# First loads issued by code that all cores share, ahead of the branch on the core's role

## The edit

A class `Begin` allocates the raw ring, the first x tile's buffer and the gains once for all roles, and issues their first loads behind the register loads and ahead of the comparison. The first x tile is read from an input of its own, `x_first`, that the host lays out in the order of the buffer; the small constants are two more columns of the gains' input. A dummy exponential on ScalarE stands there too. The roles' prologue goes on with weight block 2. Later stages take their ring and some scratch from the shared buffers.

```diff
+class Begin:
+    def __init__(self, nc, dram, ctx):
+        self.raw = ctx.enter_context(nc.sbuf_tensor("raw", [P, 4, 512], F32))
+        self.x = ctx.enter_context(nc.sbuf_tensor("x_first", [P, (2 + STREAMS) * KVL], F32))
+        self.raw_loaded = [ctx.enter_context(nc.semaphore(f"raw_loaded{j}")) for j in range(4)]
+        self.xT_loaded = [ctx.enter_context(nc.semaphore(f"xT_loaded{j}")) for j in range(2)]
+        self.items = 2
+        warm, zeroed = ctx.enter_context(nc.sbuf_tensor("warm", [P, 2], F32)), ctx.enter_context(nc.semaphore("zeroed"))
+        nc.vector.memset(warm[:, 0:1], 0.0).then_inc(zeroed, 1)
+        nc.scalar.wait_ge(zeroed, 1)
+        nc.scalar.activation(warm[:, 1:2], warm[:, 0:1], ACT.Exp)
+        self.gains = ctx.enter_context(nc.sbuf_tensor("first_gains", [P, KC + 2], F32))
+        self.gains_loaded = ctx.enter_context(nc.semaphore("first_gains_loaded"))
+        nc.sync.dma_start(self.x[:, 0:D], dram["x_first"]).then_inc(self.xT_loaded[0], 16)
+        nc.sync.dma_start(self.gains[:], dram["norm_a"]).then_inc(self.gains_loaded, 16)
+        for n in range(self.items):
+            nc.sync.dma_start(self.raw[:, n, :], dram["w_in_a"][n * P:(n + 1) * P, :]).then_inc(self.raw_loaded[n], 16)
 
 def build_all(nc, dram):
     number = nc.values_load(dram["core"], ...)
+    with ExitStack() as ctx:
+        build_roles(nc, dram, Begin(nc, dram, ctx), number)
 
             def prologue():
-                load_xT(0)
-                sp.dma_start(ga[:], dram["norm_a"]).then_inc(ga_loaded, 16)
-                sp.dma_start(consts["small"][:], dram["small"]).then_inc(ga_loaded, 16)
-                for n in range(4):
+                for n in range(begin.items, 4):
                     load_item(n)
                 load_xT(1)
                 load_xin(0)

-            xraw = late.latents[:, 0:2 * D].rearrange("p (a k n) -> p a k n", a=2, k=KC)
+            xraw = begin.x[:, 0:2 * D].rearrange("p (a k n) -> p a k n", a=2, k=KC)
-        raw = sb("a_raw", [P, 4, 512])
-        ga = sb("a_ga", [P, KC])
+        raw = begin.raw
+        ga = begin.gains

-            act.wait_ge(ga_loaded, 32)
+            act.wait_ge(ga_loaded, 16)

+    first = arrays["xT"][:, begins:begins + P].reshape(KC, P, P).transpose(1, 0, 2).reshape(P, D)
+    arrays = {**arrays, "x_first": np.ascontiguousarray(first)}
```

More of the change, by code:

```diff
@@ L148, in place, with layer_a_heads @@
         self.gate = by_row(0, 384), by_row(self.w_at, 384)
-def layer_a_heads(nc, dram, signals, kept, spent, role, late_store, x1_rows, wide, xin, og, o_stored, o_loaded, load_heads, ident, consts):
+def layer_a_heads(nc, dram, begin, signals, kept, spent, role, late_store, x1_rows, wide, xin, og, o_stored, o_loaded, load_heads, ident, consts):
     N = len(role.tiles)
@@ L203, in layer_a_heads @@
         gate = sb("a_gate", [P, 3, P])
-        junk = sb("a_junk", [P, KVL])
+        junk = begin.x[:, 2 * D:2 * D + KVL]
         cs = sb("a_cs", [P, N, 96])
@@ L225, in layer_a_heads @@
         turn_loaded = sem("a_turn_loaded")
-        raw_loaded = [sem(f"a_raw_loaded{j}") for j in range(4)]
+        raw_loaded = begin.raw_loaded
         vc_loaded = sem("a_vc_loaded")
@@ L239, in layer_a_heads @@
         squared, cchain, coef_ready, og_ready = sem("a_squared"), sem("a_cchain"), sem("a_coef_ready"), sem("a_og_ready")
-        xT_loaded, xin_loaded = ([sem(f"a_{n}_loaded{j}") for j in range(2)] for n in ("xT", "xin"))
+        xT_loaded, xin_loaded = begin.xT_loaded, [sem(f"a_xin_loaded{j}") for j in range(2)]
         x_hi, x_lo, xsquared, xms, r_ready, cs_ready = (sem(f"a_{n}") for n in
                                                         ("x_hi", "x_lo", "xsquared", "xms", "r_ready", "cs_ready"))
-        masks_loaded, masks_ready, ga_loaded = sem("a_masks_loaded"), sem("a_masks_ready"), sem("a_ga_loaded")
+        masks_loaded, masks_ready, ga_loaded = sem("a_masks_loaded"), sem("a_masks_ready"), begin.gains_loaded
         if late:
@@ L247, in layer_a_heads @@
             kpe, gckv = late.kpe, roped[:, 0, :]
-            x_ssq, x_ms, x_rms = sb("o_ssq", [P, N, 2]), sb("o_ms", [P, N]), sb("o_rms", [P, N])
-            d_ssq, d_ms, d_rms = (sb(f"d_{n}", [P, N]) for n in ("ssq", "ms", "rms"))
+            spare = begin.x[:, 2 * D + KVL:2 * D + KVL + 5 * N].rearrange("p (a n) -> p a n", n=N)
+            x_ssq, (x_ms, x_rms, d_ssq, d_ms, d_rms) = sb("o_ssq", [P, N, 2]), (spare[:, j, :] for j in range(5))
             x1_loaded, x1_stored = ([where(f"o_{n}{j}") for j in range(2)] for n, where in (("x1_loaded", sem), ("x1_stored", kept)))
@@ L739, in square_latent @@
                 wait(act, dk_squared, p)
-                act.activation(junk[:], ops[:, 0:KVL], ACT.Square, scale=KVL ** -0.5, accum_out=d_ssq[:, p:p + 1]).then_inc(dk_squared, 1)
+                act.activation(junk, ops[:, 0:KVL], ACT.Square, scale=KVL ** -0.5, accum_out=d_ssq[:, p:p + 1]).then_inc(dk_squared, 1)
             def out_projection():
@@ L1030, in _ @@
             split_x(0)
-            dve.wait_ge(ga_loaded, 32)
+            dve.wait_ge(ga_loaded, 16)
             for n in range(ITEMS):
@@ L1110, in out_projection @@
                 latent_factor(N - 1)
-            pool.wait_ge(ga_loaded, 32)
+            pool.wait_ge(ga_loaded, 16)
             token_factor(0)
@@ L1117, in layer_a_heads, with out_projection @@
     return [(x1_stored[j], 16 * x1_count(N - 1, j)) for j in range(2)] + [(latent_stored, 32 * len(role.own))] if late else []
-def out_projection(nc, dram, signals, name, tiles, R, heads, fetched, x, w, wide, whole, split_before, kept, xT_next, after, gain, ident, consts):
+def out_projection(nc, dram, begin, signals, name, tiles, R, heads, fetched, x, w, wide, whole, split_before, kept, xT_next, after, gain, ident, consts):
     N = len(tiles)
@@ L1148, in out_projection @@
             items += [((ah[:, k, 0:n], al[:, k, 0:n]), aw[k * P:(k + 1) * P, :], n, again[:, 0, k:k + 1]) for k in range(KC)]
-        raw = sb("raw", [P, 4, 512]) if whole is None else None
+        raw = begin.raw
         oin, o_loaded, load_heads = fetched if heads is None else (None, None, None)
@@ L1152, in out_projection @@
         oTh, oTl = (sb(n, [P, min(N, 2), KC, P], F32R) for n in ("oTh", "oTl"))
-        gt = sb("gt", [P, D]) if gain is not None else None
+        gt = None
+        if gain is not None:
+            gt = sb("gt", [P, D])[:] if whole is None else raw[:, 0:2, :].rearrange("p a n -> p (a n)")
         ssq, ms, rms = sb("ssq", [P, N, 2]), sb("ms", [P, N]), sb("rms", [P, N])
@@ L1222, in _ @@
             if gain is not None:
-                sp.dma_start(gt[:], gain).then_inc(g_loaded, 16)
+                sp.dma_start(gt, gain).then_inc(g_loaded, 16)
             if after is not None:
@@ L1382, in _, with project_own @@
                 lo("x", N - 1)
-def project_own(nc, dram, signals, spent, role, late, pending, queries_up, cqT, gate, consts, ident):
+def project_own(nc, dram, begin, signals, spent, role, late, pending, queries_up, cqT, gate, consts, ident):
     OWN, R = len(role.own), role.rows
@@ L1406, in project_own @@
              (sb("wh3", [P, KC, 256], F32R), sb("wl3", [P, KC, 256], F32R))]
-        raw = sb("raw", [P, 4, 384])
+        raw = begin.raw
         junk = sb("junk", [P, QL])
@@ L1540, in _, with project_b @@
                 pool.tensor_tensor(rms[0:R, m:m + 1], ms[0:R, m:m + 1], consts["mhalf"][0:R, :], ALU.pow).then_inc(r_ready, 1)
-def project_b(nc, dram, signals, spent, role, queries_up, xT, first, gains, latents, cs, cqT, gate, consts, ident):
+def project_b(nc, dram, begin, signals, spent, role, queries_up, xT, first, gains, latents, cs, cqT, gate, consts, ident):
     ckv, kpe = latents
@@ L1753, in _, with prepare_latent @@
                 pool.tensor_tensor(rms[0:count, m:m + 1], ms[0:count, m:m + 1], consts["mhalf"][0:count, :], ALU.pow).then_inc(r_ready, 1)
-def prepare_latent(nc, dram, signals, role, ahead, latents, cqT, weights, queries, keys, ident, consts):
+def prepare_latent(nc, dram, begin, signals, role, ahead, latents, cqT, weights, queries, keys, ident, consts):
     ckv, kpe = latents
@@ L1780, in prepare_latent @@
         ukh, ukl = sb("ukh", [P, HEADS, KVL], F32R), sb("ukl", [P, HEADS, KVL], F32R)
-        ukraw = sb("ukraw", [P, 2, 1024])
+        ukraw = begin.raw[:].rearrange("p (a b) n -> p a (b n)", a=2)
         kdup = sb("kdup", [P, DEEP, 2, P], F32R)
-        qn, qlat = raw[:, 0, 0:HEADS * P], ukraw[:].rearrange("p a n -> p (a n)")
+        qn, qlat = raw[:, 0, 0:HEADS * P], begin.raw[:].rearrange("p a n -> p (a n)")
         qnh, qnl = sb("qnh", [P, HEADS, R], F32R), sb("qnl", [P, HEADS, R], F32R)
@@ L1786, in prepare_latent @@
         cache = sb("cache", [P, 2, 512]) if role.sample else None
-        cs = sb("cs", [P, OWN, 96])
+        cs = sb("cs", [P, OWN, 96]) if role.sample else begin.x[:, 8 * KVL:8 * KVL + OWN * 96].rearrange("p (t n) -> p t n", n=96)
```

(45 more changed lines are left out.)

## What the kernel has to compute

```python
# layer 0, differential attention, per head of 8
h = rmsnorm(x, norm_a)
q, k, v, g = split(h @ w_in_a)            # 1024 -> 4 * 1024
q, k = rope(q), rope(k)
a = softmax(q0 @ k0.T) - lam * softmax(q1 @ k1.T)   # masked by chunks of 64
x = x + (rmsnorm(a @ v, subln) * 0.8 * silu(g)) @ w_out_a
# shared latent keys and values
ckv, kpe = rmsnorm(kv_a[:256]), rope(kv_a[256:])    # kv_a = rmsnorm(x) @ w_dkv
# layer 1, latent attention over ckv, kpe, with a silu gate
x = x + (attend(q_latent, ckv, kpe) * silu(g)) @ w_out_b
y = rmsnorm(x, norm_f)                    # y, k, v, ckv, kpe are returned
```

## The kernel as it stood

| | before |
|---|---|
| median of 3 runs | 849.79 us (847.87 to 850.07) |
| the profiled execution's own time | 849.03 us |
| its span (first to last instruction, slowest core) | 847.2 us |
| spans of cores 0 to 7 | 665.0, 700.3, 815.9, 805.1, 847.2, 842.6, 841.3, 847.2 us |
| TensorE matmuls busy | 768.2 us (91% of the span) |
| VectorE, ScalarE busy | 512.6 us (61%), 454.1 us (54%) |
| DMA queue of the loads, share of 16 engines | 23.9% |
| mean granted TensorE clock, core 7 | 0.967 |

### Profiler output for the unedited kernel

One profiled execution on the slowest core, in us unless ns is written; L12 is line 12 of the kernel. 1 busy time (PEld: TensorE's weight loads), 2 busy tenths in 40 slices (PEclk: granted clock), 3 DMA queues, 4 the chain that ended last, 5 costly groups with the idle time before them and its releaser, 6 DMA issues. The chain is left out here.

```text
span 847.2 us, 12663 instructions; the slowest of 8 cores (665.0 to 847.2 us)
## 1 busy us (share of the span) xinstructions
PE 768.2 (91%) x4004; PEld 626.3 (74%) x4004; DVE 512.6 (61%) x1249; ACT 454.1 (54%) x1299; POOL 256.4 (30%) x530
## 2 busy tenths in 40 slices
PE   1699999999999999999999999997899999666786
PEld 1477888888888888888888888886778888534563
DVE  1478757767767776776776776776533433246614
ACT  2577666656665665665665665565423322146523
POOL 0245344434444434434433434442100110100000
PEclk9899999999999999999999999999999999878899
DMA  4852111111111111111111111221632220175501
GB/s 118 254 177 98 51 32 47 39 35 45 50 35 48 32 42 44 48 38 33 47 41 44 43 40 36 72 60 62 219 114 69 73 90 1 49 255 145 193 0 38
DMA packets 54492, 62.62 MB, mean 74 GB/s; under 512 B 5968, under 2 KB 38736, under 8 KB 54416
## 3 DMA queue, kind: packets, MB, share of 16 engines
q1 hardware_dynamic: 54416, 61.71, 23.9%
HBM read 55.63 MB, written 6.06 MB: 73 GB/s over the span
## 5 line engine op out<-in xcount | busy, mean ns | idle before, releaser
L112 PE MATMUL core_a_pj<-core_wide_h,core_a_store 128*128 128x512 f32 x576 | 241.1, 419 | 18.9 <-DVE core_wide_l L865 18.2
L113 PE MATMUL core_a_pj<-core_wide_l,core_a_store 128*128 128x512 f32 x576 | 230.0, 399 | 0.0
L114 PE MATMUL core_a_pj<-core_wide_h,core_a_store 128*128 128x512 f32 x576 | 229.7, 399 | 0.0
L112 PEld LDWEIGHTS core_a_pj<-core_wide_h,core_a_store 128*128 128x128 f32 x576 | 110.2, 191 | 39.7 <-issue 18.1
L791 ACT ACTIVATE core_a_p<-core_a_sc,core_a_nmax 128x256 f32<-128x256 f32 (+7 forms) x128 | 94.7, 741 | 73.1 <-DVE core_a_nmax L963 69.6
L114 PEld LDWEIGHTS core_a_pj<-core_wide_h,core_a_store 128*128 128x128 f32 x576 | 109.9, 191 | 26.6
L113 PEld LDWEIGHTS core_a_pj<-core_wide_l,core_a_store 128*128 128x128 f32 x576 | 110.2, 191 | 20.4
L1070 POOL TENSOR_TENSOR core_a_roped<-core_a_xcos,core_a_xsin 128x128 f32<-128x128 f32 x128 | 83.1, 669 | 74.9 <-DVE core_a_xsin L1012 74.9
L777 ACT ACTIVATE core_a_aT<-core_a_tr 128x512 f32<-128x512 f32 (+2 forms) x96 | 47.2, 492 | 108.3 <-PE core_a_tr L544 108.3
L963 DVE TENSOR_REDUCE core_a_nmax<-core_a_sc 128x1 f32<-128x256 f32 (+7 forms) x128 | 97.0, 758 | 4.4
L559 PE MATMUL core_a_o<-core_a_v,core_a_aT 128*128 128x128 f32 x576 | 76.3, 278 | 0.5 <-ACT core_a_aT L777 0.4
(11 more groups left out here) (218 smaller groups left out, 1317.9 us busy)
## 6 DMA issues: line engine op xcount, KB each, us to landing
core_a_raw<-in_w_in_a SPq DMA_DIRECT2D x64, 256.0 KB, 2.8
core_ckv<-in_xT SPq DMA_DIRECT2D x8, 512.0 KB, 6.4
core_oin<-in_x SPq DMA_DIRECT2D x8, 512.0 KB, 5.1
scratch_o<-core_a_og SPq DMA_DIRECT2D x64, 64.0 KB, 1.5
core_a_raw<-in_w_out_a SPq DMA_DIRECT2D x16, 256.0 KB, 3.6
core_oin<-scratch_o SPq DMA_DIRECT2D x8, 512.0 KB, 5.6
core_a_p<-in_x SPq DMA_DIRECT2D x8, 512.0 KB, 4.0
core_w_out_b<-in_w_out_b SPq DMA_DIRECT2D x2, 2048.0 KB, 17.6
```

What stands on the lines that cost most here:

```text
L112: pe.matmul(out, stat[0], mov[0], start=first, stop=False)
L113: pe.matmul(out, stat[0], mov[1], start=False, stop=False)
L114: return pe.matmul(out, stat[1], mov[0], start=False, stop=last)
```

## A guess before measuring

TensorE, nearly full once started (516.84 us busy of 530), was to carry an earlier start to the end. At least 1 us, at most 3 us and something unpriced were summed to 3.3 us, giving 846.5 us, range 842.5 to 849.8.

## Timing with the edit

Run time stayed within half a per cent, down by 0.44%.

The changed kernel takes 847.05 us in the median of 21 runs, the kernel before 850.05 us in as many runs beside it. The ratio is 0.9956, with a 95% interval of 0.9941 to 0.9970: the change gains 0.44%, some 3 to 4 us. (The two medians alone are 3.0 us, or 0.35%, apart: they still hold three executions of the changed kernel in which one die ran at a lower granted clock, and such executions are left out of all ratios and means here.) The profiled execution of the changed kernel took 846.93 us, with a span of 845.0 us.

What follows compares the result with a forecast made beforehand.

Steps and rivals of the forecast that it cites:

- The 3.3 us: Whole kernel: total gain summed from the second x tile, the first x tile and a core staying ahead, giving 846.5 us.
- at least 1 us: Start of the kernel: lower term of the gain, from the second x tile, issued behind the jumps.
- at most 3 us: Start of the kernel: upper term of the gain, from the first x tile, issued about 2.9 us earlier at most.
- something more: End of the kernel: further gain, given no size, because a core that starts early stays ahead.
- The x tile is issued at about 3 us instead of 5.87.: SyncE's first issue on core 7: only register work fills the first 5.87 us, so at most about 2.9 us moves.
- The first weight blocks are split at about 13.5 us, some 3 us earlier.: ScalarE at the start of core 7: first weight block, split at 16.43 us before, comes some 3 us earlier.
- The whole-row layout may help a little.: First x tile's load: reading whole rows may shorten its 8.0 us from issue to split a little.
- Blocks 2, 3 and the second x tile gain only about 1 us, and the second tile holds the start back.: Loads issued behind the jumps: gain only about 1 us; TensorE needs the second tile after the first tile's four blocks.
- Five issues that take some 5 us stand ahead of those behind the jumps.: SyncE at the start: weight blocks 2 and 3 and the second x tile follow 5 issues still taking some 5 us.
- 2 MB asked for earlier lands earlier.: Load stage at the start: it is full of transfers, so 2 MB asked for earlier also lands earlier.
- The strongest way to the other side: After the jumps: blocks 2, 3 and second x tile come 3 us later, TensorE stops, about 852.5 us; chance of slower 0.07.
- A core that starts early stays ahead.: Whole span: an early start lasts to the end; core 6 with equal work ends at 841.3 us, core 7 at 847.2.

## Looking back

### Why the prediction was right, and where it was not

It said 846.5 us with a range of 842.5 to 849.8 and forecast faster as likeliest; measured were 847.05 us against 850.05, ratio 0.9956. The direction, the size and the place were right, while several terms behind them were off and made up for each other. The 3.3 us were no strict sum either: the terms were at least 1 us, at most 3 us and "something more" without a price. That the total fell within 0.3 us of the difference of the medians is in part luck.

The main cause of the gain: the first loads land while each core is still on its way through the jumps into its role's code. With the same loads put back behind the jumps, and everything else of the change kept, the average span of the four longest cores (4 to 7) was 844.4 us, with them ahead of the comparison 841.0 us (there with the tile read in the old pattern; the changed kernel itself had 841.1 us in another session), against 845.6 us before, all three in one session (standard errors 0.3 to 0.4, so ± 0.5 on a difference). So 3.4 of 4.5 us are the place of the loads. The other 1.2 us stay when the loads are put back. The trace holds two candidates for them that no run parts: a slightly earlier issue of the second x tile, and heads of layer 0 that take 68.3 us instead of 68.43, which the prediction did not have at all. The slowest core's time shows the same order less sharply (ratios 0.9969 and 0.9941 with overlapping intervals).

- *The x tile is issued at about 3 us instead of 5.87.* It was 2.27 us on core 7, 3.6 us earlier. Right in kind, a little short.
- *The first weight blocks are split at about 13.5 us, some 3 us earlier.* Mis-sized: it was 8.48 us against 16.43, almost 8 us earlier, and TensorE's first matmul moved from 18.17 to 10.64 us. I let the first issue keep its 3.52 us; it took 0.38 us at its new place, and the blocks followed at 3.19 us. From the tile's issue to its split it took 5.25 us, where it had taken 8.02, of which the issue alone had been 3.52.
- *The whole-row layout may help a little.* It does not: with the tile read in the old 512-byte pieces the ratio was 0.9941. The Trainium skill's DMA: Bandwidth & Descriptors, section Specifications, puts the smallest transfer at line rate at 512 bytes; the run agrees, as pieces of just that size lost nothing.
- *Blocks 2, 3 and the second x tile gain only about 1 us, and the second tile holds the start back.* Right. Its issue moved from 11.76 to 10.61 us in the mean of four cores, while its split moved by 2.8 us, probably as less was queued ahead of it. TensorE then waited 2.4 to 4.1 us for it, and of the 6.2 us by which the first matmul came earlier 3.2 us were left at the first transposition of rotated queries and keys (34.36 to 31.19 us, each the mean of four cores in one execution). On core 7 it was 4.3 us, the first two lines below. By the average span 4.5 us arrived at the end: the faster heads add about 0.8 us to the 3.2 between the 9th and the 64th such transposition, and the rest is within the scatter of single executions.
- *Five issues that take some 5 us stand ahead of those behind the jumps.* It is four issues (x tile, gains, two blocks), and they took 1.8 us on core 7 and at most 3.0 us on the others. The 1 us came out for another reason: the first issue behind the jumps came 3.6 us later than before.
- *2 MB asked for earlier lands earlier.* The two x tiles and four blocks make 2 MB, but only 1 MB of it stands ahead of the jumps; the second tile, with which the stage ends, was asked for only 1.15 us earlier.
- *The strongest way to the other side: the later jumps make TensorE stop, and the kernel gets slower.* The first half happened. The first issue behind the jumps moved from 5.83 to 9.42 us in the mean of four cores, and TensorE stopped. It cost nothing on balance, because the slow first issue, the gains, the constants and two blocks no longer stood behind the jumps: from the first issue there to that of the second x tile it had been 5.93 us and was now 1.19, so that tile still went out 1.15 us earlier.
- *A core that starts early stays ahead.* True for three of four. The lines that the prediction took it from were weak: in the same trace of before, cores 4 and 5 reached their first such transposition at 34.62 and 34.52 us and ended 4.6 us apart. In the profiled run core 5 was 2.3 us ahead of its own run of before at its first such transposition (32.25 against 34.52 us) and ended 2.4 us behind (845.0 against 842.6). Between its 4th and 5th such transposition (57.35 and 69.12 us) a lead of 2.1 us turned into a lag of 1.6. From 60 to 70 us its TensorE was busy 7.81 us at a granted clock of 0.83, where it had been 9.91 us at 1.00 before. ScalarE waited 2.12 us for a load of x, then worked on that tile and on a weight block, and made the copy that TensorE needed only at 64.09 us, so TensorE stood idle for 2.19 us; after that the granted clock fell to 0.50 (the lower of its two levels, 1.2 GHz) from 66 to 68 us. From the granted clocks 0.87, 0.50 and 0.78 of the three stretches of 2 us from 64 to 70 us I estimate another 1.7 us lost. A further 1.7 us went after layer 0 and is not traced. The slowest of four such cores sets the time, so an early gain is diluted by such events.

The first transposition of rotated queries and keys on core 7, before and then after:

```profile
35.89 0.69 PE L506 MATMUL core_a_tr<-core_ident,core_a_roped 128*128 128x128 f32 x2 [5.74 <-POOL core_a_roped L1070]
```

```profile
31.58 0.69 PE L503 MATMUL core_a_tr<-core_ident,core_a_roped 128*128 128x128 f32 x2 [3.06 <-POOL core_a_roped L1067]
```

Core 5 from 60 to 70 us, before and then after (window, length, busy time and count of PE, PEld, DVE, ACT, POOL, then granted clock, DMA share, GB/s), and the two waits after:

```profile
60.00:70.00 10.00, 9.91 (x49) 7.76 (x48) 8.76 (x23) 8.57 (x29) 5.63 (x13) 1.00 0.56 190
```

```profile
60.00:70.00 10.00, 7.81 (x33) 5.95 (x32) 6.96 (x18) 6.06 (x17) 4.09 (x11) 0.83 0.59 203
```

```profile
62.30 1.06 ACT L706 ACTIVATE core_oin<-core_oin 128x1024 f32<-128x1024 f32 x1 [2.12 <-DMA core_oin<-in_x]
```

```profile
64.72 0.93 PE L556 MATMUL core_a_o<-core_a_v,core_a_aT 128*128 128x128 f32 x6 [2.19 <-ACT core_a_aT L774]
```

Why moving yet more gives nothing: with the second x tile loaded early as well, its wait went, but TensorE waited 2.1 to 3.5 us for weight block 2; with four weight blocks early, it waited 0.7 to 5.8 us for the second tile. In both, 1.5 MB stood ahead of the jumps, the first issue behind them slid on to 11.8 and 11.6 us, and the time stayed (ratios 0.9952 and 0.9963; average spans 841.5 and 842.1 against 841.1 us). Of the amounts tried, two blocks and one tile are thus enough.

What stays open is how the end of the jumps is set. Four small loads of 1 KB each, ahead of the comparison, moved the first issue behind the jumps from 5.40 to 8.65 us; 1 MB in as many issues moved it to 9.42 us. The small ones were on the queue for 3.6 us in the mean, the large ones for 2.1. Counted from the end of the early issues, it followed after 2.9 us with the 4 KB, and after 5.1 us with the 1 MB. Both the issues' own time and the bytes seem to count; no run changes one of them alone. What makes a head of layer 0 a little faster is open too.

### What to carry to other kernels

Where a program branches early, the time of the jump is free for loads that every branch needs; the gain is not what the first instruction gains, but what the last of the first stage's inputs gains. Look for that input before moving the loads, and stop when the wait only changes its name: what is put ahead of the jump pushes back all that stands behind it. Do not take an equal busy time of a full engine for an equal pace; compare when the same piece of work comes round. When the metric is the slowest of several equal cores, compare their average span too; it showed a difference of 3.4 us that the metric's intervals left open.

### What the runs showed of the hardware

The first issue of a program was slow only behind the jumps. It took 2.51 to 3.52 us before the change and 2.21 to 2.91 us with the loads put back, and on all four cores of both kernels five packets of the instruction queues landed while it ran (that it waited for its code is inferred); at 2.0 to 2.3 us, ahead of the comparison, an issue of the same tile took 0.38 us. The cost did not vanish everywhere: four issues of 1 KB took 3.14 to 3.82 us there, against 1.85 to 2.25 us for four of 256 KB behind the jumps, and then the first one behind the jumps took 0.33 us.

The jumps last longer when issues stand ahead of them: the first issue behind came at 5.40 us with none, 7.85 with two, 8.65 with four small ones, 9.42 with four of 1 MB in all, and 11.6 to 11.8 us with five or six of 1.5 MB. On core 7 of the kernel before, between 0 and 6 us, 0.05 MB moved on the two instruction queues and nothing else, all of it by 4 us; in the changed kernel, with the loads moving beside it, as many packets were there only between 6 and 8 us. The Trainium skill's Runtime: NRT & Kernel Launch, section Instruction fetch mechanics, says that a taken branch outside the pages at hand has to wait for a DMA fetch of its target. The trace agrees as far as it goes: packets on the instruction queues land in the time of the jumps. That the bytes of the loads hold them up is not shown by itself, but four of the five were there by 4 us on core 7 with the four small loads of 1 KB ahead, and none in the changed kernel.

The granted clock of TensorE fell behind an idle stretch: on core 5 of the changed kernel it was 1.00 from 60 to 64 us, TensorE stood idle for 2.19 us up to 64.72 us, and from 66 to 68 us the clock was 0.50.
